# First expert tile fetched in two halves, its early rows in other places, and products added on GpSimd between gathers

**Profiler page.** One profiled execution on the slowest core, in us unless ns is written; L12 is line 12 of the kernel. 1 busy time (PEld: TensorE's weight loads), 2 busy tenths in 40 slices (PEclk: granted clock), 3 DMA queues, 4 the chain that ended last, 5 costly groups with the idle time before them and its releaser, 6 DMA issues. The chain is left out here.

```text
span 4564.8 us, 35548 instructions
## 1 busy us (share of the span) xinstructions
PE 2219.0 (49%) x11745; PEld 1075.9 (24%) x11745; DVE 2602.0 (57%) x5865; ACT 447.4 (10%) x936; POOL 2589.7 (57%) x2779
## 2 busy tenths in 40 slices
PE   7996889343053052051165787698415025025034
PEld 2434665110010010010023644365401001001001
DVE  2116568963954945946845700456983873872940
ACT  1004541000000000000000000352100000000000
POOL 1103302777767767777767563220677767767765
PEclk9997899777576576576567898789758558558568
DMA  6840033999999999999999998102899999999998
GB/s 223 278 160 30 22 109 137 396 409 409 410 409 409 409 400 409 410 401 409 409 393 407 400 403 342 69 21 100 324 409 409 410 409 408 410 404 403 410 408 333
DMA packets 453076, 1497.28 MB, mean 328 GB/s; under 512 B 60786, under 2 KB 94150, under 8 KB 446110
## 3 DMA queue, kind: packets, MB, share of 16 engines
q0 software_dynamic: 368640, 1342.34, 74.2%
q1 hardware_dynamic: 46808, 82.78, 5.3%
q10 hardware_dynamic: 37446, 69.88, 4.6%
HBM read 1477.10 MB, written 17.73 MB: 327 GB/s over the span
## 5 line engine op out<-in xcount | busy, mean ns | idle before, releaser
L1757 POOL DMA_INDIRECT experts_U<-in_peer_u_dram,experts_expert x768 | 727.4, 947 | 713.4 <-PE experts_acc L1986 442.2
L2317 DVE CUSTOM_DVE_ANT_0 experts_U<-experts_U,experts_acc 128x1024 f32<-128x1024 f32 x768 | 929.0, 1219 | 62.2 <-DMA experts_U<-in_peer_u_dram,experts_expert 35.1
L2317 DVE CUSTOM_DVE_ANT_0 experts_V<-experts_V,experts_acc 128x1024 f32<-128x1024 f32 x512 | 621.0, 1220 | 580.9 <-DMA experts_V<-in_peer_u_dram,experts_expert 562.2
L1764 POOL DMA_INDIRECT experts_V<-in_peer_v_dram,experts_turned x640 | 605.4, 946 | 273.0 <-issue 176.2
L1764 POOL DMA_INDIRECT experts_U<-in_peer_v_dram,experts_turned x640 | 608.4, 951 | 234.0 <-issue 164.1
L2133 PE MATMUL experts_pair<-small,experts_w 128*128 128x128 f32 x10 | 4.7, 475 | 1383.8 <-DVE experts_w L2276 1383.8
L2147 PE MATMUL experts_acc<-experts_U,experts_lent 128*32 128x512 f32 x2560 | 436.8, 814 | 351.1 <-DMA experts_U<-in_peer_v_dram,experts_turned 351.1
L2147 PE MATMUL experts_acc<-experts_V,experts_lent 128*32 128x512 f32 x2560 | 428.6, 800 | 325.2 <-DMA experts_V<-in_peer_v_dram,experts_turned 325.2
L1757 POOL DMA_INDIRECT experts_V<-in_peer_u_dram,experts_expert x512 | 484.9, 947 | 174.4 <-issue 104.4
L2133 PEld LDWEIGHTS experts_pair<-small,experts_w 128*128 128x128 f32 x10 | 1.8, 183 | 1386.4 <-DVE experts_w L2276 1386.4
L428 PE MATMUL proj_acc<-W,HT 128*128 128x512 f32 (+3 forms) x752 | 295.8, 547 | 17.5 <-DMA W<-in_w_in_dram 15.2
(11 more groups left out here) (273 smaller groups left out, 3080.0 us busy)
## 6 DMA issues: line engine op xcount, KB each, us to landing
proj_ada<-in_ada_w_dram ACTq DMA_DIRECT2D x40, 1024.0 KB, 5.5
W<-in_w_in_dram SPq DMA_DIRECT2D x9, 2048.0 KB, 12.8
experts_U<-in_peer_u_dram,experts_expert POOLq DMA_INDIRECT x768, 14.0
experts_QT<-in_w_in_dram ACTq DMA_DIRECT2D x12, 960.0 KB, 18.4
experts_V<-in_peer_v_dram,experts_turned POOLq DMA_INDIRECT x640, 12.9
experts_U<-in_peer_v_dram,experts_turned POOLq DMA_INDIRECT x640, 12.8
PR<-in_ada_w_dram SPq DMA_DIRECT2D x8, 1024.0 KB, 17.4
experts_U<-in_w_out_dram SPq DMA_DIRECT2D x4, 2048.0 KB, 11.8
```

Of the source, the lines that this page charges most:

```text
L1757: pool.indirect_dma_start(into, None, u_rows, bass.IndirectOffsetOnAxis(ap=s.expert[:, j % 2, k:k + 1], axis=0)).then_inc(done, 16)
L1764: pool.indirect_dma_start(into, None, v_rows, bass.IndirectOffsetOnAxis(ap=s.turned[:, j % 2, e:e + 1], axis=0)).then_inc(done, 16)
L2317: nc.vector.tensor_tensor_reduce(out=rows, in0=rows, in1=h_bank(), scale=1.0, scalar=0.0, op0=ALU.mult, op1=ALU.add, accum_out=s.dots[:, j ...
```

**Timings so far.**

| | before |
|---|---|
| median of three runs | 4569.44 us |
| the profiled execution: its span, first to last instruction | 4564.8 us |
| PE / DVE / ACT / POOL busy | 2219.0 / 2602.0 / 447.4 / 2589.7 us |
| gathers (queue q0), share of 16 DMA engines over the span | 74.2%, 1342.34 MB |
| mean rate of all DMA; in the middle of the gathers | 328 GB/s; 409 GB/s |
| one dot product of a gather (L2317, 128x1024) | 1219 ns |
| weighted sums (L2147), 320 groups of four gathers | 436.8 + 428.6 us busy, 2.7 us a group |
| GpSimd, one 128x896 add (L476) | 2081 ns |

**Task.**

```python
h2 = modulate(x, norm2_g[l], mod[3], mod[4])
x = x + mod[5] * peer_ffn(h2, peer_wq[l], peer_subkeys[l], peer_u[l], peer_v[l])

def block(hx):                                   # 128 tokens
    q = (hx @ wq).reshape(tb, 8, 2, 64)          # 8 retrieval heads
    s1, s2 = q[:, :, 0] . subkeys[0], q[:, :, 1] . subkeys[1]     # 128 keys each
    v1, i1 = top_k(s1, 16); v2, i2 = top_k(s2, 16)
    top, pos = top_k(v1[:, None] + v2[None, :], 16)
    eid = (i1 * 128 + i2)[pos]                   # 16 experts of 16384 per head
    gate = softmax(top)
    act = gelu(einsum('td,thkd->thk', hx, u[eid]))
    return einsum('thk,thkd->td', gate * act, v[eid])
```

**Change tried.** The first tile is worked in two segments of 64 slots (`segs`), each with its own dots, weights, `v` rows and sums; the other tiles stay whole. The first half of the experts is found in one stretch on VectorE before the second product half of tile 1, and the products of tiles 2 on run beside the dots of the first segment. The first 64 `u` gathers go into six places of `lent`, free of the weights; the following go into eight places (`lent` and the two buffers `turn_out`) until `U` and `V` are free. VectorE multiplies the products of tiles 2 on by the gate, and GpSimd adds them to the stream between its gathers. The first 32 dots read the token rows from SBUF rather than from the PSUM copy. The second half of the search, the normalisation and the transposes of tiles 2 on, and their queries come after the first segment. Rows for the context tokens load behind `wq`.

```diff
+    HALF = SLOTS // 2
+    segs = [(0, 0, HALF), (0, HALF, HALF)] + [(j, 0, SLOTS) for j in range(1, T)]
-    TURNED_AT = [76] + [48] * (T - 1)
+    TURNED_AT = [28, 48] + [48] * (T - 1)
+    FROM_BANK = 32
+    LENT = NT
+    HALF_STEP_AT = [0, 2, 4, 6]
+    RESIDUALS_AT = 6
+    ADDED_AFTER = 5
...
-        lent = st.sb("lent", [P, KD * TOK])
-        s.spread, s.part_out = lent[:, 0:P * 32], lent[:, P * 32:P * 32 + D]
+        lent = st.sb("lent", [P, LENT, D])
+        s.spread, s.part_out = s.U[:, 0:4].rearrange("p t d -> p (t d)"), s.U[:, 4]
+        s.pairs, spare = s.U[:, 5:7].rearrange("p t d -> p (t d)"), s.U[:, 7]
...
+        def near(p):
+            return lent[:, p] if p < LENT else turn_out[:, p - LENT].rearrange("p k n -> p (k n)")
...
+        for n in range(2 * dots_to[-1]):
+            if n < HALF:
+                p = n % LENT
+            elif n < v_number(1, 0):
+                p = (n - HALF) % RING
+            else:
+                p = (n - v_number(1, 0) + RING) % PLACES
...
             @block.gpsimd
-                pool.wait_ge(prods, 2 * T)
                 def wait_free(n):
...
+                    was = before[n]
+                    if was is None:
+                        if n == LENT - 1:
+                            pool.wait_ge(qprods, 2)
+                        elif n == HALF + LENT:
+                            pool.wait_ge(prods, 2 * T)
+                        elif n == v_number(1, 0):
                             pool.wait_ge(qprods, QUERIES)
                         return
...
+                def add_residual(k):
+                    n, off = divmod(k, RESIDUALS_AT)
+                    if off == ADDED_AFTER and 1 <= n <= 2 * (T - 2):
+                        pool.wait_ge(scaled1, 4 + n)
+                        x = m.X[:, tiles[2 + (n - 1) // 2], (n - 1) % 2 * 512:(n - 1) % 2 * 512 + 512]
+                        nc.gpsimd.tensor_tensor(x, x, half_out[:, (n - 1) % 2], ALU.add).then_inc(added1, 1)
...
             @block.tensor
                 project_out(1, 0)
-                project_out(1, 1)
                 transposes("h", 0)
                 queries(0, (0,))
-                transposes("y", 3)
                 pe.wait_ge(subbed, 1)
                 scores(0, 0)
-                project_out(2, 0)
+                project_out(1, 1)
                 scores(0, 1)
                 queries(0, (1,))
+                transposes("y", 3)
+                project_out(2, 0)
+                scores(0, 2)
                 project_out(2, 1)
...
+                late_transposes(1)
                 queries(1)
...
             @block.vector
+                average(0)
                 normalise(0)
+                evacuate("h", 0)
                 residual(1, 0)
+                for _ in retrieve_half(nc, dve, link, s, sems, ps, l, 0):
+                    pass
                 residual(1, 1)
...
+                def beside_dots(k):
+                    if k == 0 and n_s == 2:
+                        dve.wait_ge(coef_in2, 16)
+                        coefficients(0)
+                    if k == 2:
+                        average(1)
+                    if k == 4:
+                        normalise(1)
+                    n, off = divmod(k, RESIDUALS_AT)
+                    if off == 0 and 1 <= n <= 2 * (T - 2):
+                        if n == 1 and n_s == 2:
+                            dve.wait_ge(gate_in, 32)
+                        residual(2 + (n - 1) // 2, (n - 1) % 2)
+
+                def rest_of_head():
+                    for _ in retrieve_half(nc, dve, link, s, sems, ps, l, PH // 2):
+                        pass
+                    for i in range(2, T):
+                        average(i)
...
+                    for i in range(2, T):
+                        normalise(i)
...
-                for j in range(T):
+                for q, (j, first, count) in enumerate(segs):
...
-                    weigh(j)
-                    if j < T - 1:
+                    weigh(q)
+                    if q == 0:
+                        rest_of_head()
+                    elif j < T - 1:
                         for _ in retrieve(nc, dve, link, s, sems, ps, l, j + 1, (j + 1) % 2):
                             pass
```

More of the change, by code:

```diff
@@ L1509, in split_places, with choose @@
     link.hold(at)
-def choose(nc, link, s, sems, l, place, first):
+def choose(nc, link, s, sems, l, place, first, paired=False):
     HH = PH // 2
@@ L1531, in choose, with soften @@
     link.hold(at)
-    at = link.mark(nc.vector.tensor_scalar(s.chosen[:, place, heads], s.sel[:, 2, heads], float(l * EXPERTS), None, ALU.add))
+    if paired:
+        both = s.chosen[:, first // HH]
+        into, ids = both.rearrange("p (a n) -> p a n", a=2), bcast(s.sel[:, 2, heads], 1, 2)
+        got = both[:, 0:HH * TOPK]
+    else:
+        into, ids = s.chosen[:, place, heads], s.sel[:, 2, heads]
+        got = into
+    at = link.mark(nc.vector.tensor_scalar(into, ids, float(l * EXPERTS), None, ALU.add))
     yield
     link.hold(at)
-    nc.vector.tensor_copy(s.expert[:, place, heads], s.chosen[:, place, heads]).then_inc(sems.chosen, 1)
+    nc.vector.tensor_copy(s.expert[:, place, heads], got).then_inc(sems.chosen, 1)
     yield
[L1539 to L1543, removed]
+def soften(nc, dve, link, s, sems, n, place, first=0, count=PH):
+    dve.wait_ge(sems.soft, n + 1)
+    heads, sums = slice(first * TOPK, (first + count) * TOPK), s.sums[:, :, first:first + count]
+    soft = s.soft[:, heads].rearrange("p (h k) -> p h k", k=TOPK)
+    at = link.mark(nc.vector.tensor_reduce(sums[:, 0], soft, AX_X, ALU.add))
     yield
     link.hold(at)
-    at = link.mark(nc.vector.reciprocal(s.sums[:, 1], s.sums[:, 0]))
+    at = link.mark(nc.vector.reciprocal(sums[:, 1], sums[:, 0]))
     yield
     link.hold(at)
-    nc.vector.tensor_tensor(s.gate[:, place].rearrange("p (h k) -> p h k", k=TOPK), soft,
-                            stretch(s.sums[:, 1].rearrange("p (h o) -> p h o", o=1), TOPK), ALU.mult).then_inc(sems.gated, 1)
+    nc.vector.tensor_tensor(s.gate[:, place, heads].rearrange("p (h k) -> p h k", k=TOPK), soft,
+                            stretch(sums[:, 1].rearrange("p (h o) -> p h o", o=1), TOPK), ALU.mult).then_inc(sems.gated, 1)
 def retrieve(nc, dve, link, s, sems, ps, l, j, place):
@@ L1559, in retrieve, with retrieve_half, softmax_exp @@
         yield from choose(nc, link, s, sems, l, place, first)
[L1560 to L1576, removed]
+    yield from soften(nc, dve, link, s, sems, j + 1, place)
+def retrieve_half(nc, dve, link, s, sems, ps, l, first):
+    for h in range(first, first + PH // 2):
+        yield from search(nc, dve, link, s, sems, ps, h)
+    yield from split_places(nc, link, s, first, PH // 2)
+    yield from choose(nc, link, s, sems, l, 0, first, paired=True)
+    shift_scores(nc, s, sems, first, PH // 2)
+def softmax_exp(nc, act, s, sems, n, first=0, count=PH):
+    heads = slice(first * TOPK, (first + count) * TOPK)
+    act.wait_ge(sems.shifted, n + 1)
+    nc.scalar.activation(s.soft[:, heads], s.soft[:, heads], ACT.Exp).then_inc(sems.soft, 1)
 def search_sems(st):
@@ L1691, in h_bank, with tile_HT @@
             return acc[:, 1].rearrange("p a b -> p (a b)")
+        def tile_HT(i):
+            return (s.U[:, i - 1] if i else lent[:, LENT - 1]).rearrange("p (k n) -> p k n", n=P)
         def turned_into(kind, i):
-            return turn_out[:, i % 2] if kind == "y" else HT[:, :, tiles[i] * P:(tiles[i] + 1) * P]
-        wide = sorted((tiles[i], i) for i in range(2, T))
+            return turn_out[:, i % 2] if kind == "y" else tile_HT(i)
+        WIDE_TILES = T - 2
         QUERIES = 4 + PH
@@ new lines, in wide_bank, with column @@
+        def wide_bank():
+            return mod[:, 0:WIDE_TILES * P].rearrange("p (i n) -> p i n", n=P)
+        def near(p):
+            return lent[:, p] if p < LENT else turn_out[:, p - LENT].rearrange("p k n -> p (k n)")
+        def column(q, e):
+            return segs[q][2] // GROUP * (e % GROUP) + e // GROUP
+        first_fetch = [2 * sum(x[2] for x in segs[:q]) for q in range(len(segs))]
+        dots_to = [sum(x[2] for x in segs[:q]) for q in range(len(segs) + 1)]
+        groups_to = [n // GROUP for n in dots_to]
@@ new lines, in u_number, with v_number @@
+        def u_number(q, k):
+            return first_fetch[q] + k
+        def v_number(q, e):
+            return first_fetch[q] + segs[q][2] + e
+        home, turn_of, before, last_in = [], [], [], {}
+        for n in range(2 * dots_to[-1]):
[3 more added lines that the diff above has]
+                p = (n - HALF) % RING
+            else:
+                p = (n - v_number(1, 0) + RING) % PLACES
+            home.append(p)
+            before.append(last_in.get(p))
+            turn_of.append(1 if before[n] is None else turn_of[before[n]] + 1)
+            last_in[p] = n
@@ L1729, in experts @@
+        def place_of(n):
+            p = home[n]
```

(176 more changed lines are left out.)

240 lines of the change are left out of this document (86 added, 154 removed).

**Outcome.** The kernel now needs 0.67% more time.

The kernel became slower: 4598.27 us, the median of four runs (4591.91 to 4602.63), against 4569.40 us for the kernel before. The ratio is 1.0067, with a 95% interval of 1.0055 to 1.0079. The profiled execution took 4596.39 us and its span is 4594.6 us.

A forecast was written before the change was run, and what follows sets the result against it. Once gathers run, DMA was taken to bound the stage (1.25 us a gather, VectorE close beside it). Earlier begins gain 62 us, added costs take 46, leaving 16 us: 4553 us, range 4524 to 4584.

The forecast's parts named there:

- The gathers begin earlier, by 44 and 18 us: Start of gathers: dropping the gate on all products and fewer products ahead gain 44 us in layer one, 18 in two.
- the old begin of the second layer: Second layer before the change: 31 gathers lie in the window from 3200 us, so they begin near 3211.
- A `v` run with two groups in flight costs 12 us, and 5 us before its first sum: First half's 64 `v` gathers, per layer: 11.7 us for eight against 10, some 12 in all; 5 us idle before.
- The pause before the first sum: Between the half's last dot and first sum only eight places can be filled: 5 us of idle DMA per layer.
- Six places cost the first 64 gathers 6 us a layer: First 64 gathers: six places instead of eight make some 7.5 us a round; VectorE also multiplies residuals: about 6 us.
- The adds on GpSimd fit its slack: Adds to the stream, made by GpSimd between gathers, were claimed to fit its slack; no cost was counted.
- The strongest way to the other side: Both 64-gather runs: small rings refill at 1.6 us a gather, 45 us lost per layer, 4597 us; slower had 0.18.
- 62 less 46: Both layers: 62 us gained by earlier gathers less 46 us added, 23 a layer, leaves 16 us.

**Why the prediction was wrong.**

The forecast was 4553 us and faster; the kernel took 4598.27 us and was slower by 0.67%. Times of gathers below are counted from the packets of their DMA queue. The main cause is the run of the 64 `v` gathers of the first half. It has eight places (buffers for one gather each), freed in groups of four, and took 112.6 us in the first layer and 112.1 in the second, where 64 gathers take 82.0 us at the DMA engines' full rate: 61 us lost. With twelve places and the same amount of work beside it the run fell to 86.3 and 86.0 us and the kernel to 4555.25 us, faster than the 4568.86 us of the kernel before.

- *The gathers begin earlier, by 44 and 18 us: right in the sum.* Counted from the packets, they began 47.9 us earlier in the first layer and 11.3 us earlier, beside the layer's own entry, in the second: 59 us, where 62 were forecast (54.5 to 64.5 in the profiles of four variants of the changed kernel). The two halves miss in opposite ways, so that the sum fits is in part luck; the forecast also put the old begin of the second layer near 3211 us, where its first packet came at 3205.4. The search for the experts began 9.4 us earlier, where 10 were estimated.
- *A `v` run with two groups in flight costs 12 us, and 5 us before its first sum: the step that failed.* This is the `v` run above. The mechanism was the right one, but its size was off: 31 and 30 us a layer instead of 17. The round of eight gathers was put at 11.7 us, from four issues of 0.94, a landing of 5.1 and a sum of 2.7. Measured in one round it is 13.5: GpSimd issues one gather every 1.24 us, not every 0.94, as a gap of 0.30 follows each, and the sum in that round takes 3.46 us (granted clock 0.73 to 0.76 in the windows of that stretch). Over the whole run it is 14.1 us (112.6 / 8). The difference to the 10.25 us that the DMA engines need (8 x 1.28) is lost eight times. The pause before the first sum was not what was put too low: the eight gathers that open the run lost 3.4 and 3.6 us, and with twelve places still 2.9 and 2.5, where 5 were forecast.
- *Six places cost the first 64 gathers 6 us a layer: wrong in size and in cause in the first layer.* The run took 110.5 us there, 20.6 more than before, and 101.8 in the second, 3.1 more. The cause is not the number of places for the most part. With the adds to the stream, which GpSimd makes between its gathers, put back on VectorE alone the runs took 100.3 and 98.4 us. With the second operand of the first 32 dots (VectorE's products over a gather's rows) in PSUM instead of SBUF alone they took 99.7 and 93.2, and an issue on GpSimd in that stretch 975 ns instead of 1319. With both and the twelve places they took 96.6 and 92.3. In that last kernel the first 32 gathers of the first layer take 48.4 us, as before the change; the 6.7 us that remain are in the next 32 (48.2 against 41.5 us), where GpSimd does wait for places (8.4 us of its idle time from 772 to 808 us ended with a dot). Whether the six places or VectorE's other work make these late was not tried.
- *The adds on GpSimd fit its slack: wrong.* GpSimd showed 36.95 us busy of 50 before, which looks like a quarter of slack; but it needs 0.94 us and a gap of 0.30 for each gather, 1.24 of 1.28 us. With the adds put back on VectorE alone the kernel took 4583.41 us, 15 less.
- *The strongest way to the other side, both small rings at 1.6 us a gather, 4597 us:* this is nearly what happened, with 1.76 us in the `v` runs (112.6 / 64) and 1.73 and 1.59 in the first ones. In part this is luck: the first runs were slow for the adds and the operands in SBUF, not for their refill alone. "Slower" had a chance of 0.18, though the issue interval of 1.24 us stands in the timeline of the kernel before:

```profile
762.91 0.94 POOL L1757 DMA_INDIRECT experts_U<-in_peer_u_dram,experts_expert  x1 [0.30 <-issue]
764.15 0.94 POOL L1757 DMA_INDIRECT experts_U<-in_peer_u_dram,experts_expert  x1 [0.30 <-issue]
```

The two sums then stand so: forecast 62 less 46; measured 59 less 91, of which the `v` runs 61, the first runs 24, and 7 for the gathers behind them, for which the forecast had no term. By the count the last gather landed 31 us later than before.

**What to carry to other kernels.**

A ring of buffers that feeds a saturated DMA has to cover the whole round trip of a place (the step that frees it, the issues up to the group's last, a landing, the wait for the consumer) times the DMA rate; work it out from start to start of issues in the timeline, not from the busy times. Here 13.5 us at 1.28 us a gather asks for eleven places in groups of four, so twelve where there were eight; with twelve the run took 86 us instead of 112. Places that are lent to such a ring have to be free again for the next one: here the 64 gathers behind it then took 91 us instead of 85 and 86. An engine that issues DMA can be full at 74% busy: ask for its interval between issues before giving it other work, and look where its neighbours' operands lie.

**What the runs showed of the hardware.**

- GpSimd's indirect gather of 128 rows: 0.94 us busy and 0.30 us of gap, thus one in 1.24 us at best (no two of the 2,560 issues of a trace began closer together), against 1.28 us that the 16 DMA engines take for its 512 KB. The issue alone nearly sets the pace. At the least 4.9 us pass from issue to landing.
- VectorE and GpSimd slow each other through where VectorE's operands lie. Beside dots with both operands in SBUF a gather's issue took 1319 ns in the mean (up to 1974), beside dots with one operand in PSUM 975. This timeline of GpSimd with the operand in PSUM shows issues of 0.94 us next to an add:

```profile
740.13 0.94 POOL L1795 DMA_INDIRECT experts_lent<-in_peer_u_dram,experts_expert  x1 [0.30 <-issue]
741.10 1.28 POOL L1786 TENSOR_TENSOR X<-X,experts_half 128x512 f32<-128x512 f32 x1
742.53 0.95 POOL L1795 DMA_INDIRECT experts_lent<-in_peer_u_dram,experts_expert  x1 [0.16 <-issue]
743.79 0.94 POOL L1795 DMA_INDIRECT experts_lent<-in_peer_u_dram,experts_expert  x1 [0.30 <-DVE experts_dots L2415]
```

The Trainium skill (SBUF — State Buffer, "Who interferes with whom") puts a two-operand VectorE instruction in the way of GpSimd's reads, and infers that the generation of DMA descriptors, which needs the write side, is not stalled by one. Here the issue of an indirect gather is slowed by `tensor_tensor_reduce` dots, by 344 ns in the mean (1319 less 975). A gather also reads its 128 expert numbers from SBUF, so that the read side may be enough to explain it; which part of the issue waits is not shown, and the inference stands neither confirmed nor refuted.
